# Embedding norm of a hybrid decoder step: gains as single rows, spread by TensorE, and a wait between the first weight loads

## The chip, the cores and the metric

The kernel runs on one core of a Trainium2 chip. The metric is the device time of one launch in microseconds. Engines are named TensorE (PE in the profile, PEld for its weight loads), VectorE (DVE), ScalarE (ACT), GpSimd (POOL) and SyncE (SP, which only issues transfers here).

## The reference, cut to what matters

The program is one step of a decoder layer with a linear-attention group and a latent-attention group, a feed-forward block with a short convolution, and two more layer norms. The part that the change touches is its beginning, which every later stage needs:

```
def layer_norm(x, g, b):
    mu = mean(x); var = mean((x - mu) ** 2)
    return (x - mu) * rsqrt(var + 1e-5) * g + b

h  = layer_norm(concat([meta_tokens, x_prompt]), ln_emb_g, ln_emb_b)   # 1040 rows of 1024
hs = layer_norm(x_sample, ln_emb_g, ln_emb_b)                          # 32 rows
z  = h @ w_in                                                          # likewise hs; 1024 x 2224
```

`ln_emb_g` and `ln_emb_b` are vectors of 1024 fp32 numbers, the same for all rows.

## The kernel before, in words

The 1072 rows stand as nine tiles: eight of 128 rows of the prompt, and a last one with the 32 decode rows and the 16 meta tokens. Rows lie on partitions, so a gain must stand on all 128 partitions to be used by VectorE: `lng` and `lnb` are tiles of 128 x 1024 (lines 125, 126), filled by two transfers that read the same row 128 times (line 267).

The order of the work is written out by hand, one list for each engine, with semaphores between them; the first stage is `sp_ab`, `dve_ab`, `pool_ab`, `pe_ab` and `act_ab`.

SyncE issues loads in this order: x tile 0, scale, bias, weight slab 0 (230 columns of w_in, 920 KB), x tile 1, slab 1, x tiles 2 and 3, ten small constant loads, slab 2, and then the later x tiles and slabs with waits (`load_x`, `load_w`). The identity that the transposes need is loaded from ScalarE's queue (line 528).

For tile j, VectorE makes the statistics (lines 300 to 302), GpSimd turns the variance into 1/sqrt (`norm_rstd`, lines 307 and 308), and VectorE applies the norm in two passes of 1.28 us (`norm_apply`, lines 312 and 314), the first with `lng`, the second with `lnb`. Then TensorE transposes the tile in eight blocks of 128 x 128 (line 482) into PSUM banks 0 and 1, ScalarE copies them as a rounded high part `hT_hi` (line 558), and VectorE subtracts for the low part `hT_lo` (`low_half`, line 324). Weight slabs are split in the same way: ScalarE makes `w_hi` (`w_hi_act`, line 256), VectorE `w_lo` (`w_lo_dve`, line 261). Each product is then three matmuls in fp32r, high by high, high by low and low by high (`mm3`, lines 210 to 212), in a group of 24 for one tile and one slab (`mm_group`).

VectorE's order is: statistics of tile 0; norm of tile 0; low half of slab 0; low half of tile 0; statistics of tile 1; low half of slab 1; norm of tile 1; and from there a repeating pattern of statistics, low half of the tile before, norm. TensorE's order is: transposes of tile 0; group 0 (slab 0, tile 0); transposes of tile 1; group 1 (slab 1, tile 0); group 2 (slab 0, tile 1); transposes of tile 2; and so on. ScalarE's order is: w_hi of slab 0; hT_hi of tile 0; w_hi of slab 1; hT_hi of tile 1; and so on, with the results of the groups copied out from tile 2 on. Groups use PSUM banks 2 to 7 in turn.

Of the kernel before, what the change touches and what calls it, by code (L numbers as in the profile page):

```python
# [8 lines left out]
ACT = mybir.ActivationFunctionType  # L9
# [93 lines left out]
def build(nc, ins, outs):  # L103
    with ExitStack() as ctx:
# [51 lines left out]
        junk = at("junk", [P, QL], 11840)  # L156
        XS = 4
        xs = [at(f"xs{i}", [P, D], O_GATE + 4096 * i) for i in range(XS)]


        AB_TILES = list(range(1, NT)) + [0]
# [22 lines left out]
        w_split = sem("w_split")  # L184
        group_done = sem("group_done")
        group_out = sem("group_out")
        h_res = nc.dram_tensor("h_res", (T, D), F32, kind="Internal").ap()

        steps = {"dve": 0, "pool": 0, "act": 0}
# [74 lines left out]
        def sp_ab(sp):  # L264
            load_x(sp, 0)
            for t, name in ((lng, "ln_emb_g"), (lnb, "ln_emb_b")):
                sp.dma_start(t[:, :], ins[name].rearrange("(a d) -> a d", a=1).broadcast_to((P, D))).then_inc(gain_loaded, 16)
            load_w(sp, 0)
            load_x(sp, 1)
            load_w(sp, 1)  # L270
            load_x(sp, 2)
            load_x(sp, 3)
            sp.dma_start(consts[:, P:C_N], ins["c_f32"][:, P:C_N]).then_inc(const_loaded, 16)
            sp.dma_start(gmask[:, :], ins["c_mask"]).then_inc(const_loaded, 16)
            sp.dma_start(kvg[:, :], ins["mla_kv_norm_g"].rearrange("(a d) -> a d", a=1).broadcast_to((P, KVL))).then_inc(const_loaded, 16)
            for name, src in (("q_norm", ins["mla_q_norm_g"]), ("b_gate", ins["b_gate"]), ("gla_norm", ins["gla_norm_g"]),
                              ("conv_w", ins["conv_w"].rearrange("j f -> (j f)")), ("conv_b", ins["conv_b"])):
                n = src.shape[0] // P
                sp.dma_start(vrow[V_ROWS[name]:V_ROWS[name] + n, :], src.rearrange("(r c) -> r c", c=P)).then_inc(const_loaded, 16)
            sp.dma_start(lane[:, :], ins["c_lane"]).then_inc(const_loaded, 16)  # L280
            sp.dma_start(ptab[:, :], ins["page_table"].rearrange("b (w q) -> (b w) q", q=16)).then_inc(const_loaded, 16)
            load_w(sp, 2)
            for i in range(4, NT):
                load_x(sp, i)
            for s in (3, 4):
                load_w(sp, s)
            sp.wait_ge(h_ready, NT)
            for i in range(XS):
                sp.wait_ge(h_stored[i], 16 * (3 if i == 0 else 2))
            sp.dma_start(wgu[:, :], ins["w_gate_up"]).then_inc(gla_loaded, 16)  # L290
            sp.dma_start(scanm[:, :], ins["c_scan"]).then_inc(gla_loaded, 16)
            for s in range(5, len(SLABS)):
                load_w(sp, s)
# [23 lines left out]
        def dve_ab(dve):  # L317
            def low_half(j):
                i = AB_TILES[j]
                for h in range(2):  # L320

                    dve.wait_ge(hi_done, 2 * j + h + 1)
                    c, n = col0(i), rows(i)
                    nc.vector.tensor_tensor(hT_lo[:, 4 * h:4 * h + 4, c:c + n],  # L324
                                            ps[:, h, :].rearrange("p (k t) -> p k t", k=4)[:, :, 0:n],
                                            hT_hi[:, 4 * h:4 * h + 4, c:c + n].bitcast(F32),
                                            ALU.subtract).then_inc(lo_done, 1)

            for j in range(NT):
                n = rows(AB_TILES[j])  # L330
                if j == 1:
                    w_lo_dve(dve, 0)
                    low_half(0)
                dve.wait_ge(x_loaded[j % XS], x_count(j))
                norm_stats(j, n, xs[j % XS][0:n, :]).then_inc(stats_done, 1)
                if j >= 2:
                    low_half(j - 1)
                if j in (1, 6):
                    w_lo_dve(dve, {1: 1, 6: 2}[j])
                if j == 0:  # L340
                    dve.wait_ge(gain_loaded, 32)
                dve.wait_ge(rstd_done, j + 1)
                norm_apply(j, n, xs[j % XS][0:n, :]).then_inc(h_ready, 1)
            dve.wait_ge(const_loaded, N_CONST)
            nc.vector.tensor_scalar(pagef[:, :, :], ptab[:, :].unsqueeze(2).broadcast_to((2 * DEC_B, 16, 8)), 8.0, None,
                                    mult).then_inc(pages_ready, 1)
            low_half(NT - 1)
            dve.wait_ge(turned, 2 * NT + 1)
            dve_settle(nc.vector.tensor_scalar(first_row[:, :], ps[:, 1, P:P + 2 * DEC_B], lane[:, 0:1], None, add))
            nc.vector.tensor_copy(rope_at[:, :], first_row[:, :])  # L350
            for s in range(4):
                last = nc.vector.tensor_scalar(row_at[:, :, s], first_row[:, :], 4.0, float(s), mult, add)
            last.then_inc(pages_ready, 1)
            nc.vector.tensor_copy(vcol[:, :], ps[:, 1, 0:V_N]).then_inc(vcol_done, 1)
            w_lo_dve(dve, 3)
            w_lo_dve(dve, 4)

            dve.wait_ge(group_out, last_group[S_TAIL] + 1)
            dve.wait_ge(h_ready, NT)
            cos = consts[:, C_COS:C_COS + 144].rearrange("p (i f) -> p i f", i=NT)  # L360
            sin = consts[:, C_SIN:C_SIN + 144].rearrange("p (i f) -> p i f", i=NT)
            x1, x2 = zt[:, :, Z_R:Z_R + 16], zt[:, :, Z_R + 16:Z_R + 32]
            for j, (x, y) in enumerate(((x1, cos), (x2, sin), (x2, cos), (x1, sin))):
                last = nc.vector.tensor_tensor(krt[:, j, :, :], x, y, ALU.mult)
            dve_settle(last)
            nc.vector.tensor_tensor(x1, krt[:, 0, :, :], krt[:, 1, :, :], ALU.subtract)
            nc.vector.tensor_tensor(x2, krt[:, 2, :, :], krt[:, 3, :, :], ALU.add)
            dve.wait_ge(mla_rstd, 1)
            for i in range(NT):
                x = zt[:, i, Z_Q:Z_Q + QL]  # L370
                nc.vector.tensor_scalar(x, x, mrow[:, i, 2:3], None, ALU.mult)
                x = zt[:, i, Z_C:Z_C + KVL]
                nc.vector.scalar_tensor_tensor(out=x, in0=x, scalar=mrow[:, i, 3:4], in1=kvg[:, :],
                                               op0=ALU.mult, op1=ALU.mult).then_inc(rms_done, 1)

            for m in range(2):
                cumulate(dve, m)
            offsets(dve)
            w_lo_dve(dve, 5)
            products(dve)  # L380
            for s in (6, 7, 8):
                w_lo_dve(dve, s)
# [39 lines left out]
            norm_rstd(j, rows(AB_TILES[j])).then_inc(rstd_done, 1)  # L422

        def pool_ab(pool):
            pool_settle(nc.gpsimd.memset(mhalf[:, :], -0.5))
            nc.gpsimd.memset(v_t[:, 0, :], 0.0).then_inc(v_zeroed, 1)
            nc.gpsimd.memset(zt[:, 0, :], 0.0).then_inc(v_zeroed, 1)
# [23 lines left out]
        def mm_group(pe, g):  # L451
            s, what = groups[g]
            kind, _, n = SLABS[s]
            if g >= MMB:
                pe.wait_ge(group_out, g - MMB + 1)
            pe.wait_ge(w_split, s + 1)
            bank = 2 + g % MMB
            w = (w_hi[W_SLOT[s]], w_lo[W_SLOT[s]])
            if kind in "qk":
                m, b = what  # L460
                c, n = NB[b]
                for k in range(KC):
                    last = mm3(ps[:, bank, 0:n], [x[:, k, P * m:P * m + P] for x in w],
                               [x[:, k, c:c + n] for x in (hT_hi, hT_lo)], k == 0, k == KC - 1)
            else:
                c = col0(what)
                for k in range(KC):
                    last = mm3(ps[:, bank, 0:n], [x[:, k, c:c + P] for x in (hT_hi, hT_lo)],
                               [x[:, k, 0:n] for x in w], k == 0, k == KC - 1)
            last.then_inc(group_done, 1)  # L470

        def pe_ab(pe):
            pe.wait_ge(ident_loaded, 16)
            g = 0
            for j, i in enumerate(AB_TILES):
                if j >= 1:
                    pe.wait_ge(lo_done, 2 * j)
                    mm_group(pe, g)
                pe.wait_ge(h_ready, j + 1)
                for h in range(2):  # L480
# [46 lines left out]
        def act_ab(act):  # L527
            act.dma_start(ident, ins["c_f32"][:, 0:P]).then_inc(ident_loaded, 16)

            def out_group(g):  # L530
# [4 lines left out]

                    act.wait_ge(decayed, 1)
                if kind in "vt" and what == 0:
                    act.wait_ge(v_zeroed, 2)
                bank = 2 + g % MMB
                if kind in "qk":  # L540
                    m, b = what
# [7 lines left out]
                    dst = dst[0:r, what, c:c + n]  # L549
                nc.scalar.activation(dst, src, ACT.Silu if kind == "g" else ACT.Copy).then_inc(group_out, 1)  # L550

            g = 0
            w_hi_act(act, 0)
            for j, i in enumerate(AB_TILES):
# [2382 lines left out]
```

## Time and profile before

| | |
|---|---|
| median of 3 runs | 1624.76 us (1621.07 to 1631.67) |
| profiled execution | 1627.94 us, span 1626.1 us |
| TensorE matmul busy | 1533.8 us, 94% of the span |
| VectorE busy | 931.4 us, 57% |
| ScalarE busy | 667.7 us, 41% |
| GpSimd busy | 164.8 us, 10% |
| mean transfer rate | 105 GB/s over the span |

Busy times of engines overlap and do not add up to the span. The profiled execution is one launch, and durations from it are compared with its own time. In the timeline a line gives the start, the duration, the engine, the line of the kernel, the operation, what it writes and reads, how many instructions were merged, and in brackets how long the engine was idle before and what released it. A name with q behind it (SPq) is the queue of an engine that issues a transfer; its duration is that of the issue, not of the transfer. One matmul of plain fp32 operands can stand as several instructions.

### The profile page before, as it was taken

To read this page: it belongs to the slowest core of one execution; us is meant where nothing else is said; L and a number is where in the kernel's file an instruction comes from. 1 tells how busy PE (TensorE), PEld (TensorE's weight loads), DVE (VectorE), ACT (ScalarE), POOL (GpSimd) and SP (SyncE) were. 2 spreads that over 40 slices of the span, in tenths; PEclk is the share of its full clock that TensorE was granted. 3 is DMA by queue.
4 is the path that set the end of the run, shared out by engine and by line. 5 is a ranking of instruction groups with operands and counts; after the bars stand their busy time and mean duration, and the time that the engine had idled before them with its cause. 6 is when DMAs were issued, how large, how long until landed. Compare 5 with 4: busy or idle time off the path is not lost.

```text
span 1626.1 us, 28979 instructions
## 1 busy us (share of the span) xinstructions
PE 1533.8 (94%) x11157; PEld 1286.9 (79%) x11157; DVE 931.4 (57%) x1761; ACT 667.7 (41%) x1283; POOL 164.8 (10%) x265
## 2 busy tenths in 40 slices
PE   6999998899999978889999999999999999999994
PEld 5989997556666655556888999999999998877683
DVE  7524303556455544456668777777777764454495
ACT  2246222633456533235122655555555543332341
POOL 2100000200000023431111000000000000000030
PEclk9999998999899989999999999999999999999997
DMA  7212111110000055565223222222222237645492
GB/s 253 98 44 60 50 53 36 50 53 14 27 1 27 1 202 194 196 203 191 78 88 96 66 78 78 78 78 73 73 76 78 78 117 270 184 149 188 152 302 83
DMA packets 108805, 171.50 MB, mean 105 GB/s; under 512 B 9786, under 2 KB 75192, under 8 KB 108680
## 3 DMA queue, kind: packets, MB, share of 16 engines
q1 hardware_dynamic: 93882, 117.74, 22.6%
q0 software_dynamic: 14688, 52.43, 9.3%
q8 instruction: 63, 1.03, 0.3%
q14 instruction: 28, 0.23, 0.0%
q10 hardware_dynamic: 144, 0.07, 0.0%
HBM read 142.59 MB, written 27.62 MB: 105 GB/s over the span
## 4 chain that ended last, share of the span: by engine, by line
PE 67%; DVE 3%; issue 2%; ACT 1%; another core or an unknown queue 0%; POOL 0%; ACTq 0%; DVEq 0%; POOLq 0%
PE ps L2261 9%; PE ps L2260 9%; PE ps L2259 9%; PE ps L210 7%; PE ps L211 7%; PE ps L212 7%; PE ps L1606 4%; PE ps L1268 4%; PE ps L1627 2%; PE ps L1305 2%; PE ps L1282 2%; PE ps L1653 2%; PE ps L2783 1%; DVE pastT L1703 1%
## 5 line engine op out<-in xcount | busy, mean ns | idle before, releaser
L2259 PE MATMUL ps<-t_hi,op_hi 128*128 128x266 f32 (+1 forms) x672 | 192.3, 286 | 2.4 <-DVE gap_hi L2483 2.4
L2261 PE MATMUL ps<-t_hi,op_lo 128*128 128x266 f32 (+1 forms) x672 | 192.8, 287 | 0.0
L2260 PE MATMUL ps<-t_lo,op_hi 128*128 128x266 f32 (+1 forms) x672 | 192.6, 287 | 0.0
L210 PE MATMUL ps<-w_hi,hT_hi 128*128 128x256 f32 (+2 forms) x504 | 141.8, 281 | 3.3 <-DVE hT_lo L324 3.3
L2261 PE MATMUL ps<-h1T_hi,op_lo 128*128 128x266 f32 x504 | 144.1, 286 | 0.0
L2260 PE MATMUL ps<-h1T_lo,op_hi 128*128 128x266 f32 x504 | 143.4, 285 | 0.0
L2259 PE MATMUL ps<-h1T_hi,op_hi 128*128 128x266 f32 x504 | 143.4, 284 | 0.0
L210 PE MATMUL ps<-d_hi,g_hi 128*128 128x512 f32 x352 | 140.8, 400 | 1.2 <-issue 1.2
L212 PE MATMUL ps<-w_hi,hT_lo 128*128 128x256 f32 (+2 forms) x504 | 141.2, 280 | 0.0
L211 PE MATMUL ps<-w_lo,hT_hi 128*128 128x256 f32 (+2 forms) x504 | 141.1, 280 | 0.0
L211 PE MATMUL ps<-d_lo,g_hi 128*128 128x512 f32 x352 | 138.9, 395 | 0.0
L212 PE MATMUL ps<-d_hi,g_lo 128*128 128x512 f32 x352 | 138.7, 394 | 0.0
L2259 PEld LDWEIGHTS ps<-t_hi,op_hi 128*128 128x128 f32 x672 | 127.5, 190 | 2.6 <-DVE gap_hi L2483 2.6
L2260 PEld LDWEIGHTS ps<-t_lo,op_hi 128*128 128x128 f32 x672 | 127.8, 190 | 0.0
L2261 PEld LDWEIGHTS ps<-t_hi,op_lo 128*128 128x128 f32 x672 | 127.3, 189 | 0.0
L210 PEld LDWEIGHTS ps<-w_hi,hT_hi 128*128 128x128 f32 x504 | 96.8, 192 | 3.8 <-DVE hT_lo L324 3.7
L2616 DVE TENSOR_TENSOR g_lo<-g_raw,g_hi 128x384 fp32r<-128x384 f32 (+1 forms) x66 | 33.6, 509 | 113.4 <-ACT d_hi L2610 113.3
L2609 ACT ACTIVATE g_hi<-g_raw 128x384 fp32r<-128x384 f32 (+1 forms) x66 | 32.3, 489 | 160.4 <-PE ps L212 86.8
L212 PEld LDWEIGHTS ps<-w_hi,hT_lo 128*128 128x128 f32 x504 | 97.3, 193 | 0.0
L211 PEld LDWEIGHTS ps<-w_lo,hT_hi 128*128 128x128 f32 x504 | 96.7, 192 | 0.0
L2259 PEld LDWEIGHTS ps<-h1T_hi,op_hi 128*128 128x128 f32 x504 | 95.2, 189 | 0.0
L2260 PEld LDWEIGHTS ps<-h1T_lo,op_hi 128*128 128x128 f32 x504 | 95.0, 189 | 0.0
(351 smaller groups left out, 3469.2 us busy)
## 6 DMA issues: line engine op xcount, KB each, us to landing
d_raw<-in_w_down SPq DMA_DIRECT2D x66, 512.0 KB, 3.6
f_raw<-in_w_ffn_in SPq DMA_DIRECT2D x88, 256.0 KB, 3.3
g_res<-gap_lo SPq DMA_DIRECT2D x22, 528.0 KB, 3.6
g_raw<-g_res SPq DMA_DIRECT2D x44, 192.0 KB, 4.0
w_raw<-in_w_in SPq DMA_DIRECT2D x6, 1024.0 KB, 5.1
xs<-in_x_prompt SPq DMA_DIRECT2D x8, 512.0 KB, 3.6
h_res<-xs POOLq DMA_DIRECT2D x8, 512.0 KB, 3.0
wo_raw<-in_w_o SPq DMA_DIRECT2D x2, 2048.0 KB, 7.5
```

The lines of the kernel that those rows point to most:

```text
L210: nc.tensor.matmul(out, ah, bh, start=start, stop=False)
L211: nc.tensor.matmul(out, ah, bl, start=False, stop=False)
L212: return nc.tensor.matmul(out, al, bh, start=False, stop=stop)
L1268: last = nc.tensor.matmul(ps[:, bank + b, 0:w], qT[0:QD, h, c:c + P], kT[0:QD, h, NS + 512 * b:NS + 512 * b + w], start=True, stop=True)
L1282: last = nc.tensor.transpose(ps[:, 4 + g % 2, P * t:P * t + P], probs[k % 2][:, P * b:P * b + P], ident)
L1305: last = nc.tensor.matmul(ps[VD * e:VD * e + VD, bank, 0:P], v_h[:, b, VD * h:VD * h + VD], ptb[(k - 1 + e) % 3][:, b, :], start=b == 0, s ...
L1606: last = nc.tensor.transpose(ps[:, n % TURN_BANKS, P * j:P * j + P], src, ident)
L1627: last = nc.tensor.matmul(ps[32 * b:32 * b + 32, bank, 0:n], q, x, start=c == 0, stop=c == 2)
L2259: nc.tensor.matmul(o, ah, bh, start=FIRST_IN[q] and k == 0, stop=False, skip_group_check=again)
L2260: nc.tensor.matmul(o, ah, bl, start=False, stop=False, skip_group_check=again)
L2261: last = nc.tensor.matmul(o, al, bh, start=False, stop=k == 3, skip_group_check=again)
L2616: nc.vector.tensor_tensor(g_lo[m % SPL][:, 0:n], g_raw[m % RAW][:, 0:n], g_hi[m % SPL][:, 0:n].bitcast(F32), sub)
```

## The change

`lng` and `lnb` are loaded as one row each, on partition 0. GpSimd sets a row of 128 ones before its other memsets. TensorE, ahead of everything else, multiplies the row of ones with each half of each gain row: four fp32 matmuls with one contraction row and 512 columns, into PSUM banks 2 to 5. ScalarE, ahead of everything else, waits for all four and copies the four banks to `lng` and `lnb` on all 128 partitions. VectorE's first norm waits for the four copies where it waited for the two transfers. On SyncE's queue a wait for slab 0's landing stands ahead of the load of slab 1. Group 0 on TensorE now waits for the first half of the tile's low part before its first four blocks and for the second half before the rest, where it waited for both at once. A count that ScalarE waits for goes from 2 to 3, for the added memset.

```diff
+        ones = at("ones", [1, P], O_GATE + 17408)
...
+        gain_step = sem("gain_step")
...
         def sp_ab(sp):
             load_x(sp, 0)
             for t, name in ((lng, "ln_emb_g"), (lnb, "ln_emb_b")):
-                sp.dma_start(t[:, :], ins[name].rearrange("(a d) -> a d", a=1).broadcast_to((P, D))).then_inc(gain_loaded, 16)
+                sp.dma_start(t[0:1, :], ins[name].rearrange("(a d) -> a d", a=1)).then_inc(gain_loaded, 16)
             load_w(sp, 0)
             load_x(sp, 1)
+            sp.wait_ge(w_loaded[0], 16)
             load_w(sp, 1)
...
                 if j == 0:
-                    dve.wait_ge(gain_loaded, 32)
+                    dve.wait_ge(gain_step, 8)
...
         def pool_ab(pool):
+            nc.gpsimd.memset(ones[:, :], 1.0).then_inc(v_zeroed, 1)
...
                 for k in range(KC):
+                    if g == 0 and k % 4 == 0:
+                        pe.wait_ge(lo_done, k // 4 + 1)
...
         def pe_ab(pe):
+            pe.wait_ge(v_zeroed, 1)
+            pe.wait_ge(gain_loaded, 32)
+            for q in range(4):
+                nc.tensor.matmul(ps[:, 2 + q, :], ones[0:1, :], (lng, lnb)[q // 2][0:1, 512 * (q % 2):512 * (q % 2) + 512],
+                                 start=True, stop=True).then_inc(gain_step, 1)
...
                 if j >= 1:
-                    pe.wait_ge(lo_done, 2 * j)
+                    if j > 1:
+                        pe.wait_ge(lo_done, 2 * j)
                     mm_group(pe, g)
...
-                    act.wait_ge(v_zeroed, 2)
+                    act.wait_ge(v_zeroed, 3)
...
+            act.wait_ge(gain_step, 4)
+            for q in range(4):
+                nc.scalar.activation((lng, lnb)[q // 2][:, 512 * (q % 2):512 * (q % 2) + 512], ps[:, 2 + q, :],
+                                     ACT.Copy).then_inc(gain_step, 1)
             g = 0
             w_hi_act(act, 0)
```

## Rows read from the trace of the kernel before

**Rows 1.** the page, part 4: the chain of waits, shares of the span.
```profile
PE 67%; DVE 3%; issue 2%; ACT 1%; another core or an unknown queue 0%; POOL 0%; ACTq 0%; DVEq 0%; POOLq 0%
```

**Rows 2.** timeline from the start, SyncE's queue and GpSimd: start us, us, engine, line.
```profile
0.73 0.10 POOL L425 MEMSET mhalf<- 128x8 f32 x1 [0.29 <-POOLq L2927]
0.74 0.39 SPq L240 DMA_DIRECT2D xs<-in_x_prompt  x1
1.64 0.43 SPq L267 DMA_DIRECT2D lnb<-in_ln_emb_b  x1
2.12 0.44 SPq L250 DMA_DIRECT2D w_raw<-in_w_in  x1
3.57 0.57 SPq L250 DMA_DIRECT2D w_raw<-in_w_in  x1
4.18 4.91 SPq L240 DMA_DIRECT2D xs<-in_x_prompt  x2
```

**Rows 3.** DMA issues, KB each, us to landing; then of all loads on L250.
```profile
lnb<-in_ln_emb_b SPq DMA_DIRECT2D x1, 512.0 KB, 6.6
xs<-in_x_sample SPq DMA_DIRECT2D x1, 128.0 KB, 2.2
DMA to landing us min/median/max: 5.1/5.2/11.9
```

**Rows 4.** the same timeline, VectorE.
```profile
4.50 0.70 DVE L300 BATCH_NORM_STATS2 stat<-xs 128x6 f32<-128x512 f32 x1 [4.50 <-DMA xs<-in_x_prompt]
8.30 1.28 DVE L312 SCALAR_TENSOR_TENSOR xs<-xs,stat,lng 128x1024 f32<-128x1024 f32 x1 [2.27 <-DMA lnb<-in_ln_emb_b]
13.01 2.08 DVE L261 TENSOR_TENSOR w_lo<-w_raw,w_hi 128x1840 fp32r<-128x1840 f32 x1 [2.11 <-ACT w_hi L256]
15.01 1.28 DVE L324 TENSOR_TENSOR hT_lo<-ps,hT_hi 128x512 fp32r<-128x512 f32 x2
16.20 0.68 DVE L300 BATCH_NORM_STATS2 stat<-xs 128x6 f32<-128x512 f32 x1
17.64 2.02 DVE L261 TENSOR_TENSOR w_lo<-w_raw,w_hi 128x1840 fp32r<-128x1840 f32 x1
21.75 1.28 DVE L314 SCALAR_TENSOR_TENSOR xs<-xs,stat,lnb 128x1024 f32<-128x1024 f32 x1
```

**Rows 5.** the same timeline, ScalarE.
```profile
11.24 1.74 ACT L256 ACTIVATE w_hi<-w_raw 128x1840 fp32r<-128x1840 f32 x1 [8.78 <-DMA w_raw<-in_w_in]
12.89 1.06 ACT L558 ACTIVATE hT_hi<-ps 128x512 fp32r<-128x512 f32 x2
```

**Rows 6.** the same timeline, TensorE.
```profile
11.05 1.94 PE L482 MATMUL ps<-consts,xs 128*128 128x128 f32 x8 [11.05 <-DVE xs L314]
21.39 0.42 PE L212 MATMUL ps<-w_hi,hT_lo 128*128 128x230 f32 x1
23.09 1.09 PE L482 MATMUL ps<-consts,xs 128*128 128x128 f32 x8 [1.29 <-DVE xs L314]
```

**Rows 7.** stretches, TensorE only: from:to, us, busy (count), granted clock, DMA share, GB/s.
```profile
16.30:21.60 5.30, 5.26 (x24) 1.00 1.06 318
30.00:60.00 30.00, 29.30 (x263) 1.00 0.38 143
```

**Rows 8.** timelines of TensorE around its plain fp32 matmuls.
```profile
335.31 1.88 PE L1073 MATMUL ps<-w_uv_p,ckvT 128*128 128x512 f32 x4
337.03 0.82 PE L1067 MATMUL ps<-consts,zt 128*128 128x128 f32 x6
114.61 1.55 PE L525 MATMUL ps<-aT,wgu 16*128 16x356 f32 x2 [2.38 <-ACT t_x L615]
```

**Rows 9.** stretches of two us behind that last matmul, the columns of group 7.
```profile
114.00:116.00 2.00, 1.39 (x2) 0.56 0.00 0
120.00:122.00 2.00, 2.00 (x11) 0.73 0.00 0
```

## The prediction

> **What bounds the kernel now.** The views were read in this order. The chain of waits comes first: its steps are matmuls for two thirds of the span [rows 1], so what holds TensorE back is what counts, and the question for this change is when TensorE starts and whether it is then kept fed. The list of stretches answers the second half: from 30 to 60 us TensorE is busy 29.30 of 30 us [rows 7], so once it runs, every later group follows the one before it, and a shift of the point where the steady run begins becomes a shift of the end. That point is 23.09 us, the transposes of the second tile, which waited for VectorE [rows 6]. The first weight group, at 16.3 to 21.6 us, is not yet part of it, because TensorE stands idle behind it.
>
> So the change has to be judged by when VectorE finishes the norm of the second tile: 21.75 + 1.28 = 23.03 us [rows 4]. Followed backwards in VectorE's own order, everything there is one unbroken queue. The first norm starts at 8.30 us, held by the bias landing (issued at 1.64, landed 6.6 later, at 8.24) [rows 2 to 4]. The low half of slab 0 follows at 13.01, held by ScalarE's w_hi, which ran at 11.24 when the slab had landed [rows 4, 5]. Then come the low half of the first tile (15.01), the statistics of the second (16.20), the low half of slab 1 (17.64) and the norm that ends at 23.03. There are thus two starting shots: the gains at 8.3 and slab 0 at 11.2.
>
> **Part 1, the loads.** Two broadcasts of 512 KB each become two rows of 4 KB. They are still issued second and third on SyncE's queue, behind the first tile. That tile woke VectorE at 4.50 us [rows 4]. A later small load (128 KB) took 2.2 us from issue [rows 3], so the bias cannot land before 1.64 + 2.2 = 3.8; the upper end is the old 8.24. The rows sit behind the first tile and are tiny, so I take 0.4 us behind it: 4.9 us, an estimate. Slab 0 took from 8.24 to 11.24 for 920 KB, about 307 KB per us; 1,016 KB less ahead of it brings it 3.3 us forward, to about 7.9 us (an estimate too, since part of the next tile moves in that time).
>
> **Part 2, the spread.** It puts work in front of the first norm that was not there: four fp32 matmuls with a 512-column moving operand and four PSUM copies. [...] I take 6.9.
>
> [...]
>
> ScalarE waits for all four matmuls and then makes four copies of 512 columns from PSUM; two such copies took 1.06 us [rows 5], 0.47 to 0.6 each, so 2.05 us. The gains are ready at 4.9 + 6.9 + 2.05 = 13.85 us, **5.55 us later than the first norm starts now**.
>
> **From the gains to the second norm.** Behind the copies ScalarE makes w_hi of slab 0 (1.74 us [rows 5]), ready at +1.75 after the gains; the slab is there since 7.9. VectorE needs 13.01 - 8.30 - 2.11 = 2.6 us for the first norm (2.11 is its idle time there [rows 4]) and comes to w_lo at +2.65; its wait of 2.11 us disappears. Next the low half of the tile follows w_lo by 15.01 - 13.01 = 2.0, at +4.65. Its first half needs transposes (from +2.7, eight in 1.94 [rows 6]) and a copy (by +4.3), so it is ready; the second half ends about 0.05 late. From the start of that low half to the end of the second norm it is 23.03 - 15.01 = 8.02 as now. Sum: 2.65 + 2.0 + 8.02 + 0.05 = 12.7 us behind the gains, where it is 14.7 now: that is the 2 us which the earlier slab 0 gives back. The second norm ends at 13.85 + 12.7 = 26.55, and 26.55 - 23.03 = **3.5 us later**.
>
> **Edits that cost nothing, and their cover.** The memset of the ones row is of the kind that takes 0.10 us at 0.73 [rows 2] and is over long before the gain rows land. The half-group waits let TensorE start its first group 0.6 us sooner after the first low half; the group (5.3 us from about 19.2, to 24.4) ends 2.1 us ahead of 26.55, so this is hidden; it would count only with the second norm earlier than 24.4. The new wait of SyncE sits ahead of slab 1, two x tiles, the ten constant loads and slab 2. Today the queue is itself stuck from 4.18 to 9.09 in the two x issues [rows 2], so behind a wait to 7.9 they go out at about the old time. Slab 1 is issued at 8.0 instead of 3.57 and lands, by the usual 5.2 us, at 13.2, at worst by 11.9 at 19.9 [rows 3]. ScalarE comes to it at 13.85 + 5.25 = 19.1 and needs 1.74 us, and VectorE asks for the result at +7.3 = 21.15. I take 13.2, as 1 MB less is queued; the worst end costs 0.5 us. The x tiles are wanted only after the second norm.
>
> The sum is made on the profiled execution: 1627.94 us for its 1626.1 us span, plus 3.5. That execution is 0.2% above the median of the runs shown, 1624.76, and the forecast in their terms is 1624.76 + 3.5 = **1628.3 us**.
>
> **The rivals.**
> (a) *The spread is cheap.* If a gain matmul were one pass like the fp32r ones, 0.22 us per 230 columns at the lower level [rows 7] makes 0.49 for 512, 1.95 us for four. The gains would be ready at 4.9 + 1.95 + 2.05 = 8.9, the second norm at 21.6, 1.4 us earlier than now: 1623.4 us, faster. The point from which it decides is gains ready at 10.3 us (23.03 - 12.7). [...] Chance 0.06.
> (b) *The clock is lost at the restart.* A gap of 2.38 us behind busy matmuls was followed by a low stretch [rows 8, 9], a gap of about 1.3 us (21.8 to 23.09) was not [rows 6]. The forecast has 2.1 us there, in between. A low stretch of 6.4 us like the one from 114.6 does the work of 3.2, so 3.2 us more: 1631.5 us. Chance 0.20.
> (c) *The gain rows land late,* as late as the broadcasts (8.24), since they share the queue with big loads: all moves by 3.3 us, 1631.6 us. For it: their order in the queue is unchanged; against: half a megabyte is gone ahead of the bias. Chance 0.06.
> (d) *The delay is absorbed,* or the change is void: a later wait not tied to the start takes it up, or the bandwidth was never the limit. 1624.8 us. For it: 33% of the chain is not TensorE's [rows 1]; against: each later load waits for this kernel's own progress. Chance 0.08.
> My forecast has the remaining 0.60.
>
> **Range and chances.** The cases reach from 1623.4 to 1631.6. The runs of the unchanged kernel lie between 1621.07 and 1631.67, so a median carries some 2 us on either side. 1622 to 1634 leaves out no case and perhaps 2 in 10 by scatter. About 1% (16 us) is what a measurement can tell from no change here, and all cases together stay within 7 us: within 1% 0.96, slower 0.03, faster 0.01, the last two for something I have not seen. The direction is forecast as slightly slower.
>
> **What would show it.** In the profile after: eight matmul instructions on the gain tiles at about 4.9 to 11.8 us, 0.86 us apart; four copies to about 13.9; the first norm at about 13.9 instead of 8.30; no idle time of VectorE before w_lo of slab 0; slab 0 landed before 9 us; the second tile's transposes at about 26.6 instead of 23.09, and the same offset of 3.5 us in the steady run, at 60 us for instance. Wrong would be: gains ready before 10.3 us (a), matmuls at half rate behind 26.6 (b), a first gain matmul at 8 us (c), or equal offsets at the start but none at the end (d).

## The result, and the profile after

The changed kernel takes 1632.91 us (median of 20 runs, 1628.1 to 1636.62) where the kernel before takes 1626.45 us (median of 20, 1621.07 to 1631.67): a ratio of 1.0039, 95% interval 1.0027 to 1.005, or 6.5 us slower by the medians. The profiled execution has a span of 1629.6 us, 3.5 us more than the one of before. That this is less than the medians say has to do with single executions, and is taken up below.

TensorE in the changed kernel, from the timeline (start, duration, what, count, and the idle time ahead of it):

```profile
5.25 3.75 PE L482 MATMUL ps<-lng,ones 1*128 1x512 f32 x4 [5.25 <-DMA lnb<-in_ln_emb_b]
8.80 3.62 PE L482 MATMUL ps<-lnb,ones 1*128 1x512 f32 x4
17.30 1.94 PE L494 MATMUL ps<-consts,xs 128*128 128x128 f32 x8 [4.89 <-DVE xs L317]
27.41 1.09 PE L494 MATMUL ps<-consts,xs 128*128 128x128 f32 x8 [2.08 <-DVE xs L317]
```

The four gain matmuls are eight instructions and last from 5.25 to 12.42 us (8.80 + 3.62). The second tile's transposes, which started at 23.09 us [rows 6], start at 27.41. Two paces of TensorE are seen in these traces, called the lower and the higher level in what follows: in the kernel before, the 24 matmuls of 230 columns of the first weight group took 5.26 us, 0.22 each, and 263 in the steady run 29.30, 0.11 each [rows 7], and eight transposes took 1.94 us at 11.05 and 1.09 at 23.09 [rows 6]. The second tile's transposes are short here (eight in 1.09 us), so TensorE is at its higher level behind them, as it was before.

ScalarE and SyncE's queue in the same timeline:

```profile
12.45 1.08 ACT L566 ACTIVATE lng<-ps 128x512 f32<-128x512 f32 x2 [9.99 <-PE ps L482]
13.42 1.09 ACT L566 ACTIVATE lnb<-ps 128x512 f32<-128x512 f32 x2
14.38 1.76 ACT L258 ACTIVATE w_hi<-w_raw 128x1840 fp32r<-128x1840 f32 x1
8.35 0.38 SPq L252 DMA_DIRECT2D w_raw<-in_w_in  x1
```

ScalarE starts its copies at 12.45, when the last matmul is done, and its w_hi of slab 0 at 14.38, where it was 11.24 [rows 5]. The slab had long landed: SyncE, which waits for it, goes on at 8.35.

VectorE, and its first instruction behind the whole embedding norm, which serves as **the mark** in what follows (in the kernel before it starts at 66.45 us):

```profile
14.55 1.29 DVE L315 SCALAR_TENSOR_TENSOR xs<-xs,stat,lng 128x1024 f32<-128x1024 f32 x1 [8.39 <-ACT lnb L566]
17.07 2.07 DVE L263 TENSOR_TENSOR w_lo<-w_raw,w_hi 128x1840 fp32r<-128x1840 f32 x1
19.06 0.69 DVE L327 TENSOR_TENSOR hT_lo<-ps,hT_hi 128x512 fp32r<-128x512 f32 x1
26.07 1.28 DVE L317 SCALAR_TENSOR_TENSOR xs<-xs,stat,lnb 128x1024 f32<-128x1024 f32 x1
70.79 0.21 DVE L348 TENSOR_SCALAR pagef<-ptab 16x128 f32<-16x128 int32 x1
```

The first norm starts at 14.55 instead of 8.30 [rows 4] and no idle time is left in front of w_lo. From the gains to the end of the second norm (26.07 + 1.28 = 27.35) it is 12.8 us. The mark is late by 4.3 us, as the second norm is: TensorE's steady run passes the shift on unchanged.

### The profile page after: what moved, and what is told of

Its sections match the earlier page's. It is cut to its first block, busy times and chain, and to the rows that moved or that the text cites. A ratio compares the mean times of both kernels' runs of the same rounds, so it can differ in the third digit from the quotient of the medians.

```text
span 1629.6 us, 29001 instructions
## 1 busy us (share of the span) xinstructions
PE 1538.0 (94%) x11165; PEld 1286.7 (79%) x11165; DVE 931.8 (57%) x1761; ACT 669.8 (41%) x1287; POOL 165.2 (10%) x266
## 4 chain that ended last, share of the span: by engine, by line
PE 67%; DVE 3%; issue 2%; ACT 1%; another core or an unknown queue 0%; DMA 0%; POOL 0%; SPq 0%; ACTq 0%; DVEq 0%; POOLq 0%
PE ps L2277 9%; PE ps L2276 9%; PE ps L2275 9%; PE ps L212 7%; PE ps L213 7%; PE ps L214 7%; PE ps L1284 4%; PE ps L1622 4%; PE ps L1643 2%; PE ps L1321 2%; PE ps L1298 2%; PE ps L1669 2%; PE ps L2799 1%; DVE pastT L1719 1%
```

## The experiments

The experiments ran later, in three sets on three chips (1, 4 and 15 in the record), on which the kernel before takes 1616.9, 1616.2 and 1615.8 us. Each ratio is to runs of the kernel before in the same set. "Late" and "early" are against the first trace of the kernel before, and each experiment has one trace.

**Theory S**: the gain matmuls and copies stand in front of the first norm, and nothing else in the change matters. **Rival W**: SyncE's wait delays loads that are needed. Three runs take the parts apart.

The spread without the two kinds of waits:

```diff
-            sp.wait_ge(w_loaded[0], 16)
...
-                    if g == 0 and k % 4 == 0:
-                        pe.wait_ge(lo_done, k // 4 + 1)
...
-                    if j > 1:
-                        pe.wait_ge(lo_done, 2 * j)
+                    pe.wait_ge(lo_done, 2 * j)
```

> The changed kernel without the wait on SyncE's queue and without the half-group waits: single rows and the spread alone. Theory S (the spread's fp32 matmuls and copies hold up the first norm, everything else is covered): gains ready at 14.5 us and the second tile's transposes at 27.4 us as in the changed kernel, time 4 to 6.5 us above the kernel before. Rival W (the later issue of slab 1 and the x tiles is what costs): second tile's transposes near 23, time within 2 us of the kernel before.

Measured: 1620.49 us, ratio 1.0026 (1.0015 to 1.0037). The first norm starts at 14.44, the second tile's transposes at 27.30. The spread alone has the whole delay of the transposes. But the mark is late by 5.8 us, 1.6 more than the transposes, and that was not expected by either. The medians are less clear than the trace: the spread alone costs 3.6 us (2.4 to 6.0), the whole change 6.5 (4.4 to 8.1). The intervals overlap, so whether the two waits add to the price of the spread, by some 3 us, is not settled.

The waits without the spread:

```diff
-                sp.dma_start(t[0:1, :], ins[name].rearrange("(a d) -> a d", a=1)).then_inc(gain_loaded, 16)
+                sp.dma_start(t[:, :], ins[name].rearrange("(a d) -> a d", a=1).broadcast_to((P, D))).then_inc(gain_loaded, 16)
...
-                    dve.wait_ge(gain_step, 8)
+                    dve.wait_ge(gain_loaded, 32)
```

with the gain matmuls and the gain copies left out.

> The kernel before with the wait on SyncE's queue and the half-group waits, but with the broadcast loads and no spread. Theory S: slab 0 lands at 11.2 as before, slab 1 goes out at 11.3 and lands near 16.5 instead of 15.5; w_lo of slab 1 is late by 0.6 us, second tile's transposes at 23.7, time +0.6 us, not to be told from no change. Rival W: transposes at 26 to 27.4 and +4 us or more.

Measured: 1616.86 us, ratio 1.0001 (0.9988 to 1.0015). The timeline of this run, the load of slab 1 and the two halves made from it:

```profile
11.32 0.38 SPq L252 DMA_DIRECT2D w_raw<-in_w_in  x1
16.58 1.74 ACT L258 ACTIVATE w_hi<-w_raw 128x1840 fp32r<-128x1840 f32 x1 [2.54 <-DMA w_raw<-in_w_in]
18.35 2.08 DVE L263 TENSOR_TENSOR w_lo<-w_raw,w_hi 128x1840 fp32r<-128x1840 f32 x1 [0.54 <-ACT w_hi L258]
```

The load goes out at 11.32 instead of 3.57 [rows 2], w_hi of slab 1 is a microsecond late and w_lo 0.7 late [rows 4], yet the transposes start at 23.00, not 23.7: the 0.7 us were taken from a wait of VectorE for GpSimd that stood behind w_lo (0.77 us in the kernel before, none here). Rival W is out: the two kinds of waits alone cost nothing that the time shows. In the changed kernel the wait on SyncE gains nothing that a run shows either. The mark, though, is late by 1.5 us, 1.6 more than the transposes again.

The four matmuls made twice:

```diff
             for q in range(4):
+                nc.tensor.matmul(ps[:, 2 + q, :], ones[0:1, :], (lng, lnb)[q // 2][0:1, 512 * (q % 2):512 * (q % 2) + 512],
+                                 start=True, stop=True)
+            for q in range(4):
                 nc.tensor.matmul(ps[:, 2 + q, :], ones[0:1, :], ...
```

> The changed kernel with the four gain matmuls made twice. Theory S: TensorE stays at the lower level while it works with one contraction row, as it did for 7.2 us in the changed kernel, so 6.9 us more: gains ready at 21.4, second tile's transposes at 34.3, 11.2 us behind the kernel before, and the time the same 6.9 us above the changed kernel (about +13). Rival C (work of any kind raises the clock, and the start is otherwise covered): the second four take 3.4 us, gains at 18, transposes at 31.

Measured: 1629.87 us, ratio 1.0075 (1.0055 to 1.0094), 13.0 us over the kernel before. TensorE's timeline:

```profile
5.16 3.75 PE L482 MATMUL ps<-lng,ones 1*128 1x512 f32 x4 [5.16 <-DMA lnb<-in_ln_emb_b]
8.71 3.62 PE L482 MATMUL ps<-lnb,ones 1*128 1x512 f32 x4
12.12 3.62 PE L485 MATMUL ps<-lng,ones 1*128 1x512 f32 x4
15.53 3.62 PE L485 MATMUL ps<-lnb,ones 1*128 1x512 f32 x4
34.14 1.97 PE L497 MATMUL ps<-consts,xs 128*128 128x128 f32 x8 [3.00 <-DVE xs L317]
```

Each pair takes 3.41 us (12.12 - 8.71, 15.53 - 12.12), 1.71 us a matmul and 0.85 an instruction, so the array keeps one pace, the lower level, all the way from 5.16 to 19.1 us (in the run with full-height matmuls ahead, below, four of these instructions come 0.43 us apart). The transposes start at 34.14, 6.7 us behind the changed kernel. The added matmuls (twice 3.41 us) come out one for one at the transposes, and as 6.5 us in the time (13.0 against 6.5): theory S holds for the place, rival C falls. The transposes are long this time (eight in 1.97 us instead of 1.09), a sign of the lower level behind them.

**What the price of the spread is made of.** Four half rows on partitions 0, 32, 64 and 96, four row groups of the array:

```diff
+        grow = at("grow", [P, 512], O_QG)
...
+                for h in range(2):
+                    q = 2 * (t is lnb) + h
+                    sp.dma_start(grow[32 * q:32 * q + 1, :], ins[name][512 * h:512 * h + 512]...).then_inc(gain_loaded, 16)
...
-                nc.tensor.matmul(ps[:, 2 + q, :], ones[0:1, :], (lng, lnb)[q // 2][0:1, ...
+                nc.tensor.matmul(ps[:, 2 + q, :], ones[32 * q:32 * q + 1, :], grow[32 * q:32 * q + 1, :],
```

The row of ones stands on all partitions here, so that each half row meets it on its own partition.

> The changed kernel with the four half rows loaded to partitions 0, 32, 64 and 96 and the row of ones on all partitions, so that the four gain matmuls work in four different row groups of the array. Theory S (the price is the array time of four one-row fp32 matmuls one behind the other): side by side they take 1.75 us instead of 6.9; gains ready at 9.2, w_lo of slab 0 at 11.85, second tile's transposes at 22.0 us, 1.1 us earlier than in the kernel before. Rival Q (the groups do not overlap, or landing and copies are the price): gains ready at 14.5 and transposes at 27.4 as in the changed kernel.

Measured: 1618.02 us, ratio 1.0008 (0.9997 to 1.002).

```profile
5.48 2.09 PE L485 MATMUL ps<-grow,ones 1*128 1x512 f32 x8 [5.48 <-DMA grow<-in_ln_emb_b]
22.64 1.97 PE L497 MATMUL ps<-consts,xs 128*128 128x128 f32 x8 [3.09 <-DVE xs L320]
```

Eight instructions in 2.09 us instead of 7.17: matmuls on the four row groups do overlap. The gains are ready at 9.74 and the transposes start at 22.64, 0.45 us earlier than before; theory S said 22.0, rival Q is out. And still the mark is late, by 2.4 us: behind 22.64 something costs 2.8 us. Something other than the start of the second norm is at work.

Each copy waiting for its own matmul:

```diff
-            act.wait_ge(gain_step, 4)
             for q in range(4):
+                act.wait_ge(y_last_stored, q + 1)
...
-                    dve.wait_ge(gain_step, 8)
+                    dve.wait_ge(gain_step, 2)
```

The gain matmuls count up a semaphore that is otherwise used only at the very end, and VectorE waits for the bias's copies between the two passes of the first norm.

> The changed kernel, but each copy waits for its own matmul only, and the first pass of the first norm waits for the scale's two copies only. Theory S: last matmul still at 12.4, last copy at 13.05, w_hi of slab 0 at 13.05 and w_lo at 14.85 instead of 17.07; second tile's transposes at 25.2, 2.2 us earlier than in the changed kernel and 2.1 us behind the kernel before, time about +2 to +4 us on the kernel before. Rival: what is saved is given back in front of the second norm, transposes near 27.4.

Measured: 1619.57 us, ratio 1.0019 (1.0008 to 1.003). ScalarE's timeline:

```profile
7.29 0.60 ACT L572 ACTIVATE lng<-ps 128x512 f32<-128x512 f32 x1 [4.82 <-PE ps L488]
9.00 0.60 ACT L572 ACTIVATE lng<-ps 128x512 f32<-128x512 f32 x1 [1.11 <-PE ps L488]
10.71 0.60 ACT L572 ACTIVATE lnb<-ps 128x512 f32<-128x512 f32 x1 [1.11 <-PE ps L488]
12.41 0.60 ACT L572 ACTIVATE lnb<-ps 128x512 f32<-128x512 f32 x1 [1.11 <-PE ps L488]
12.90 1.73 ACT L258 ACTIVATE w_hi<-w_raw 128x1840 fp32r<-128x1840 f32 x1
```

The copies now stand between the matmuls and the last is done at 13.0; w_lo starts at 14.67 instead of 17.07, and the transposes at 24.75, 2.7 us before those of the changed kernel. So what stood behind the last matmul was a real part of the price: 1.5 us in the copies (14.51 against 13.01), 0.9 in the first pass of the norm, which no longer waits for the bias, and 0.3 in what follows.

Both together:

> Both together: four row groups, copies and first pass each waiting for its own part. Theory S: matmuls done at 7.1, scale at 8.2, last copy at 9.2, w_lo of slab 0 at 11.0, second tile's transposes at 21.1 us, 2 us earlier than in the kernel before; the time 0 to 2 us under it, if no stretch of the clock is lost for it. Rival C2 (a longer gap of TensorE behind its first group lets the clock fall, which takes the gain back): transposes at 21 but spaced 0.2 us, and the mark at 66.5 us early by less than 1 us.

Measured: 1616.23 us, ratio 0.9995 (0.9982 to 1.0008). First norm at 8.58, w_lo at 11.18, transposes at 21.44, 1.65 us earlier than before; but the mark is late by 1.1. That is rival C2, and more of it than it had said: the gain was taken back and 1.1 us with it.

Work of full height ahead of the gain matmuls:

```diff
+            for _ in range(3):
+                nc.tensor.matmul(ps[:, 7, :], ones[:, 0:P], ones[:, :], start=True, stop=True)
             pe.wait_ge(gain_loaded, 32)
```

> The changed kernel with three more fp32 matmuls of 128 contraction rows and 512 columns on a tile of ones, ahead of the wait for the gain rows, their result not used. Theory L (the level of the clock is half of the price of the spread, and full-height work raises it): the three take 5.1 us from 1.4 to 6.5, the gain matmuls then 0.86 us each, gains ready near 12.2, transposes near 25 us, 2.4 us before the changed kernel. Rival N (the level does not rise that early): gain matmuls from 6.5 to 13.4, gains at 15.7, transposes at 28.6, 1.2 us behind the changed kernel.

Measured: 1620.57 us, ratio 1.0023 (1.0014 to 1.0033).

```profile
1.32 5.49 PE L481 MATMUL ps<-ones 128*128 128x512 f32 x6 [1.32 <-POOL ones L428]
6.74 2.34 PE L484 MATMUL ps<-lng,ones 1*128 1x512 f32 x4
8.91 1.88 PE L484 MATMUL ps<-lnb,ones 1*128 1x512 f32 x4
```

During or right behind 5.4 us of work with 128 contraction rows the level rises: the second four instructions start 0.43 us apart, where they were 0.85 apart, and are done at 10.8 although the first began 1.5 us later. Theory L is right in kind: gains are ready at 12.9 and the transposes start at 25.78, 1.6 us before those of the changed kernel where 2.4 had been expected. What one-row matmuls did not do in 14 us, full-height ones did in 5.4. But again the transposes are the long ones (eight in 1.97 us), and the mark is late by 5.4 where the transposes are late by 2.7.

**The clock behind the first group.** Here a view by stretches tells more than the timeline: matmuls in four us behind the second tile's transposes (busy and count, the granted clock, the transfers). First trace of the changed kernel:

```profile
27.40:31.40 4.00, 3.99 (x36) 1.00 0.47 179
```

Both of them together (groups and chase):

```profile
21.40:25.40 4.00, 3.96 (x19) 1.00 0.46 181
```

36 matmuls and transposes against 19, in equal times with TensorE always busy. The clock column reads 1.00 in both, so the count has to be read, not the column. **Theory K**: ahead of the second norm TensorE idles, in the kernel before for 1.3 to 1.5 us, in the eight other programs run so far for 1.8 to 3.1, and behind the longer gap the lower level comes back for some microseconds. Four runs test that. The changed kernel once more:

> The changed kernel once more, for a second trace and a ratio on the chip of the other experiments. Theory K (the extra over the 4.3 us of the start is the clock: behind its first group TensorE idles 2.1 to 2.5 us, after which the next groups run at the lower level in most executions, though not in the first trace): transposes at 27.4, low for some us behind them, the mark at 66.5 us late by 5.8 and not by 4.3; time +4 to +6.5. Rival D (the extra comes from a later stage): mark late by 4.3 again.

Measured: 1622.56 us, ratio 1.0039 (1.0026 to 1.0053), the same ratio as in the first set of runs.

```profile
27.40:31.40 4.00, 3.99 (x21) 0.57 0.53 179
```

21 in the same stretch where the first trace had 36. The transposes start at 27.41 as in the first trace, and the mark is late by 6.0 us instead of 4.3: this execution lost 1.6 us more with the same program. Now ten matmuls in the gap:

```diff
+                if j == 1:
+                    for k in range(10):
+                        nc.tensor.matmul(ps[:, 7, 0:230], hT_hi[:, k % KC, col0(1):col0(1) + P], w_hi[0][:, k % KC, 0:230],
+                                         start=True, stop=True)
                 pe.wait_ge(h_ready, j + 1)
```

> The changed kernel with ten more fp32r matmuls of 230 columns between TensorE's first group and the wait for the second norm, into a bank not yet in use, their result not used. They last 2.1 us at the lower level and fill the gap. Theory K: the clock is high behind the second norm, transposes at 27.4, the mark at 66.5 late by 4.3, time about 2 us under the changed kernel of this call. Rival D: mark and time as in the changed kernel of this call.

Measured: 1619.93 us, ratio 1.0026 (1.0017 to 1.0035). Transposes at 27.10, short ones (eight in 1.09 us), 36 in the four us behind them, the mark late by 4.0. By the medians it is 2.6 us under the changed kernel beside it; the intervals of the two ratios overlap, so this size rests on the marks (6.0 against 4.0), and 0.3 us of it is a gain row that landed sooner.

> Four row groups, copies chased, and the same ten matmuls in the gap. Theory K: transposes of the second tile at 21.4, the groups behind them at the higher level, the mark at 66.5 early by 1.7 us where it was late by 1.0 without the ten; time 1 to 2 us under the kernel before, which is at the edge of what this can tell. Rival D: mark late by 1.0, time as the kernel before.

Measured: **1613.17 us, ratio 0.9984 (0.9976 to 0.9993)**, faster than the kernel before beyond its interval and the only variant that is. Its interval still touches that of the same kernel without the ten matmuls (0.9982 to 1.0008, another set), so what the ten are worth is again read from the trace.

```profile
5.40 2.09 PE L491 MATMUL ps<-grow,ones 1*128 1x512 f32 x8 [5.40 <-DMA grow<-in_ln_emb_b]
19.25 1.64 PE L502 MATMUL ps<-w_hi,hT_hi 128*128 128x230 f32 x10
21.45 1.09 PE L507 MATMUL ps<-consts,xs 128*128 128x128 f32 x8 [0.55 <-DVE xs L354]
```

```profile
21.40:25.40 4.00, 3.95 (x36) 1.00 0.41 158
```

The gap is 0.55 us, 36 fall into the stretch where 19 did, and the mark is early by 1.6 us instead of late by 1.1. Last, the half-group waits alone in the kernel before:

> The kernel before with the half-group waits alone. TensorE's first group starts and ends 0.6 us sooner, so its gap ahead of the second norm grows from 1.3 to 1.5 us to about 2. Theory K: the transposes stay at 23.1, but the lower level returns behind them and the mark at 66.5 is late by 1.5, as it was with these waits and SyncE's together; time +0 to +2 us. Rival H (a group started sooner can only help or be hidden): high behind 23.1, mark unchanged.

Measured: 1617.37 us, ratio 1.0008 (0.9994 to 1.0022), which tells nothing by itself. The trace does. The same four us in the second trace of the kernel before, and in this run:

```profile
23.10:27.10 4.00, 3.98 (x36) 1.00 0.52 173
```

```profile
23.00:27.00 4.00, 3.99 (x22) 0.59 0.53 179
```

Transposes at 23.01, a gap of 2.6 us ahead of them where it was 1.3 [rows 6], 22 instead of 36 behind them, and the mark late by 1.5. An edit that lets TensorE start sooner on work that nobody waits for moved idle time in front of the work that is waited for, and behind it the level was low in this trace.

**What theory K leaves out.** The spacing inside the first group tells which level TensorE had before the gap: 0.21 us at the lower (24.70 to 24.91 in the first trace of the changed kernel), 0.11 at the higher (24.41 to 24.52 in the second). The last matmul of that group, in the first trace of the changed kernel, in the second, and with groups and chase:

```profile
24.91 0.42 PE L214 MATMUL ps<-w_hi,hT_lo 128*128 128x230 f32 x1
24.52 0.28 PE L214 MATMUL ps<-w_hi,hT_lo 128*128 128x230 f32 x1
19.02 0.42 PE L215 MATMUL ps<-w_hi,hT_lo 128*128 128x230 f32 x1
```

In the second trace the spacing falls to 0.11 us from 24.07 on, so the level had risen and was low again at 27.41. It is the same in seven of the nine traces that are low behind the gap; in two of the seven (the spread alone, the waits alone) it falls only behind the transposes. With groups and chase the group ran at the lower level to its end and so did what followed, so nothing was lost: the level had not yet risen. In the run with full-height matmuls ahead, the level had fallen again behind the gain matmuls (the first tile's transposes, at 15.68, took 1.94 us) and stayed low on both sides of the gap; the stretch from 20 to 30 us reads 0.50 in the clock column:

```profile
20.00:30.00 10.00, 7.93 (x38) 0.50 0.42 151
```

In the first traces of both kernels the group was low to its last matmul (0.21 us apart, the last at 21.39 and at 24.91) and the transposes were fast (eight in 1.09 us), so there the level rose between the two. The gap is not independent of the level either: a group that speeds up ends sooner, which is how the gap grew from 2.08 to 2.61 us between two traces of one program. What the runs do show is that with the gap filled, in two programs, the level was up behind it (with groups and chase it rose during the ten matmuls, which took 1.64 us where the lower level would take 2.1), and that a low stretch there costs 1.6 to 2.9 us.

A yardstick for all of this, the kernel before again:

> The kernel before, unchanged, as a yardstick for the scatter and for a second trace of it. Theory P (low stretches of TensorE's clock come and go between executions of one kernel): ratio 1 within 0.15%, the second tile's transposes at 23.1 as before, but low stretches later than 100 us at other places or in another number, which moves later marks by 1 to 3 us. Rival: the trace has the same low stretches as the first one (110 to 122 us among them), and the marks agree within 0.3 us to the end.

Measured: 1615.85 us, ratio 0.9989 (0.9977 to 1.0001). The mark agrees within 0.1 us, but TensorE is at the higher level at 115 us (the fp32 matmul at 114.65 takes 0.86 us), where the first trace shows the lower one (1.55 us) [rows 8, 9], for 2 us before it falls there too (the clock column reads 1.00 from 114 to 116 us and 0.50 from 117 to 120), and the later marks are early by 1.4. They stay early by 0.8 to 2.4 up to 580 us, and then gain 9 us more between 585 and 757 us. In every trace of the three later sets that stretch was 8.5 to 11.6 us shorter than in the first trace of the kernel before, whatever the program; in the first trace of the changed kernel it was not. What differs in that stretch was not looked into. So single traces may be compared up to the mark, but not by their ends.

## Why the prediction was right, and what it missed

The direction and the path were right, and the time lay in the stated range, but the shift was only half forecast: 3.5 us against 6.5. The forecast of 1628.3 us is 4.6 below the measured 1632.91; 1.7 of that is the base, 1624.76 as the median of three runs and 1626.45 as that of twenty, and 3.0 is the shift. It is the room left for scatter that kept the time inside 1622 to 1634.

**The landing of the gain rows** (4.9 us, an estimate) was 5.25; an error of 0.35 that goes on to the end. **The gain matmuls** were put at 6.9 us. No run before the result shows that figure. It was the author's estimate: the value projection's two fp32 matmuls of 512 columns are four instructions, from 335.31 to 337.03 us, 0.43 us each [rows 8]; two instructions for a gain matmul, at half that pace, as it is at the start [rows 7], make 1.72 us, and four make 6.9. The changed kernel's trace has 7.17 instead, in eight instructions, and the run with the four made twice has 1.71 us a matmul. The low number of rows was no help: with 128 contraction rows a matmul took 1.8 us (three in 5.4, in the run with full-height matmuls ahead). Rival (a), 0.49 us a matmul, is refuted by the trace itself. **The copies** (2.05 us) took 12.45 to 14.51. The sum to this point was 13.85 and came out at 14.5. **From the gains to the second norm** 12.7 us were forecast and 12.8 measured, with the idle time in front of w_lo gone as said. **Covered edits**: slab 1 and SyncE's wait cost nothing, as argued; slab 0 landed at 8.3 (estimate 7.9).

The shift of 3.5 us at the second norm was thus 4.3 us in the trace, and it reached the mark unchanged in the first trace. **The step that was mis-sized is rival (b)**, the clock at the restart. It was given 0.20 because the gap forecast, 2.1 us, lay between one with the higher level behind it and one with the lower. In the ten traces with a gap of 1.8 to 3.1 us ahead of the second tile's transposes the lower level stood behind it nine times, at 1.6 to 2.9 us a time (the mark's shift less the transposes'); the first trace of the changed kernel is the exception. In the four with 0.55 to 1.54 us it never did. So (b) should have been the likeliest case. That its 6.7 us are near the 6.5 of the medians is partly luck: the start was 0.8 us later than forecast, and the low stretch cost 1.6 us in the second trace of the changed kernel where (b) had taken 3.2. The two add up to 6.0; the last half microsecond has no place in the traces.

One sentence of the prediction was wrong in kind: the half-group waits were put down as hidden, at nothing. They are hidden as work, but TensorE's first group starts 0.6 us sooner and the gap behind it is longer. In the changed kernel they are not needed for the low stretch, since the run without them (gap 1.8) has it too; in the kernel before both traces with them (the waits alone, and these alone) have it where two without them do not. What they cost in a median was too small to measure: the intervals of the two runs reach from -1.9 to +3.6 us.

Rivals (c) and (d) did not occur. Why the level is up once and low at another time behind the same gap stays open. Further on, the traces show the same thing without any difference ahead of it. This is, in the first trace of the changed kernel, the matmul which in the kernel before ran at the lower level behind a gap of 2.38 us [rows 8]:

```profile
118.95 0.86 PE L537 MATMUL ps<-aT,wgu 16*128 16x356 f32 x2 [2.38 <-ACT t_x L631]
```

The same gap, and 0.86 us instead of 1.55, and marks that were late by 4.4 us at 102 us were late by 1.4 at 133. Of the fourteen traces, all with 2.3 to 2.4 us of idle time there, seven lose some 3 us (the first of the kernel before among them), five lose nothing and two about half; both traces of the changed kernel are among the five. This is most of why the first one's span is only 3.5 us longer: it had no low stretch at the second norm, and none here, where the trace that it is compared with had one. Neither the length of the gap alone nor the order of the work decides.

## What to carry to other kernels

The broadcast by TensorE was cheap in bytes (8 KB instead of 1 MB) and dear in time, with plain fp32 operands and first in the program: 512 columns cost 1.7 us at the lower level with one contraction row, and 1.8 with 128 (three in 5.4 us). So spread such rows over the row groups (2.09 us instead of 7.17 here), copy each piece as it is done (transposes 2.7 us sooner), and compare the sum with the transfer that it replaces. Work moved off the path can still cost (the half-group waits alone: the mark late by 1.5 us): look at which side of it the idle time of TensorE ends up, and try filling the gap ahead of the path's next step; here both programs that did so had the higher level behind it. For effects of some microseconds read a mark close behind the change in several traces; the ends of two traces of one program can differ by more (the kernel before: 1.4 us around 115 us, 9 us between 585 and 757 us).

## What the runs showed of the hardware

Through 14 us of one-row fp32 matmuls without a pause TensorE stayed at its lower level (0.85 us an instruction of 512 columns); with 5.4 us of full-height ones it rose to the higher one (0.43 us) during them or right behind. Four one-row fp32 matmuls on four row groups took 2.09 us where one behind the other they took 7.17. The granted-clock column read 1.00 in stretches at the start that were at half rate by their counts (19 against 36 in 4 us). Four sets of runs put the kernel before at 1626.45, 1616.91, 1616.23 and 1615.84 us, and the traces have nearly all of the 10 us between the first set and the others in one stretch of 170 us in the middle; whether it is the chip is not shown.
